# LayerNorm weights of five later stages spread by one-hot products instead of broadcast transfers; the last two LayerNorms spread over 128 partitions

**Trace summary.** How to read it: one execution, slowest core, us unless ns; L and a number is a source line. 1 busy time by engine, 2 the same in 40 slices (tenths; PEclk the granted TensorE clock), 3 DMA queues, 4 the chain that set the end, 5 groups by cost and what they waited for, 6 DMA issues and landing times.

```text
span 848.1 us, 11561 instructions; the slowest of 8 cores (842.4 to 848.1 us)
## 1 busy us (share of the span) xinstructions
PE 812.2 (96%) x4916; PEld 628.2 (74%) x4916; DVE 573.5 (68%) x639; ACT 392.6 (46%) x420; POOL 33.4 (4%) x36
## 2 busy tenths in 40 slices
PE   6999999999999999969999999999999999999984
PEld 5999999999988888848768866555655556666541
DVE  3988888888654323896675459888898888851113
ACT  5654554555432222155543446777667775710000
POOL 0100000000000000251000000000000000000000
PEclk9999999999999999999999999999999999999997
DMA  8523322233374223634436599999999999999991
GB/s 264 173 94 126 106 100 100 100 117 131 102 248 148 100 87 105 199 124 154 150 115 204 153 343 327 341 350 345 332 332 345 344 346 318 335 341 338 342 333 52
DMA packets 27427, 183.71 MB, mean 217 GB/s; under 512 B 3356, under 2 KB 3484, under 8 KB 7152
## 3 DMA queue, kind: packets, MB, share of 16 engines
q1 hardware_dynamic: 26080, 178.92, 62.8%
q0 software_dynamic: 1296, 4.05, 1.7%
HBM read 182.70 MB, written 0.26 MB: 216 GB/s over the span
## 4 chain that ended last, share of the span: by engine, by line
PE 77%; issue 10%; DVE 8%; ACT 3%; POOL 1%; DMA 1%; SPq 0%; POOLq 0%; DVEq 0%; ACTq 0%
PE ps L550 23%; PE ps L551 23%; PE ps L552 23%; DVE w_lo L1562 1%; PE ps L967 1%; DMA xn<-x_tokens 1%; PE ps L561 1%; POOL rstd L2111 1%; DVE stats L1603 1%; PE ps L859 1%; PE ps L1035 1%; DVE xn L1600 1%; POOL w_lo L2119 1%; DVE T_lo L1647 1%; DVE xn L1618 1%
## 5 line engine op out<-in xcount | busy, mean ns | idle before, releaser
L1562 DVE TENSOR_TENSOR w_lo<-raw_more,w_hi 128x2048 fp32r<-128x2048 f32 x41 | 93.9, 2291 | 13.9 <-ACT w_hi L1205 13.7
L1562 DVE TENSOR_TENSOR w_lo<-raw,w_hi 128x2048 fp32r<-128x2048 f32 (+1 forms) x35 | 80.1, 2289 | 21.8 <-ACT w_hi L1205 21.7
L550 PE MATMUL ps<-T_hi,left_hi 128*128 128x256 f32 x320 | 89.6, 280 | 1.1 <-issue 0.5
L551 PE MATMUL ps<-T_lo,left_hi 128*128 128x256 f32 x320 | 89.3, 279 | 0.0
L550 PE MATMUL ps<-w_hi,xo_hi 128*66 128x512 f32 x224 | 89.1, 398 | 0.0
L551 PE MATMUL ps<-w_lo,xo_hi 128*66 128x512 f32 x224 | 88.3, 394 | 0.0
L552 PE MATMUL ps<-w_hi,xo_lo 128*66 128x512 f32 x224 | 88.0, 393 | 0.0
L550 PE MATMUL ps<-B_hi,left_hi 128*128 128x256 f32 x304 | 85.7, 282 | 0.0
L551 PE MATMUL ps<-B_lo,left_hi 128*128 128x256 f32 x304 | 85.4, 281 | 0.0
L1205 ACT ACTIVATE w_hi<-raw_more 128x2048 fp32r<-128x2048 f32 x41 | 78.4, 1911 | 13.5 <-PE ps L552 13.5
L1205 ACT ACTIVATE w_hi<-raw 128x2048 fp32r<-128x2048 f32 (+1 forms) x35 | 64.3, 1837 | 29.2 <-PE ps L552 19.4
(11 more groups left out here) (247 smaller groups left out, 1655.5 us busy)
## 6 DMA issues: line engine op xcount, KB each, us to landing
raw<-stream SPq DMA_DIRECT2D x57, 1024.0 KB, 6.9
raw_more<-stream SPq DMA_DIRECT2D x56, 1024.0 KB, 16.5
raw_block<-stream SPq DMA_DIRECT2D x39, 1024.0 KB, 15.9
raw_freed<-stream SPq DMA_DIRECT2D x6, 1024.0 KB, 31.8
raw<-stream SPq DMA_DIRECT2D x6, 768.0 KB, 4.4
xn<-x_tokens SPq DMA_DIRECT2D x8, 512.0 KB, 7.8
raw_block<-stream SPq DMA_DIRECT2D x2, 576.0 KB, 14.6
raw<-stream SPq DMA_DIRECT2D x2, 512.0 KB, 9.8
```

Of the source, the lines that this page charges most:

```text
L550: pe.matmul(dst, left[0], right[0], start=first, stop=False, **more)
L551: pe.matmul(dst, left[0], right[1], start=False, stop=False, **more)
L1562: dve.tensor_tensor(lo[:, cut], raw[RAW_SLOT[u]][:, cut], hi[:, cut], ALU.subtract).then_inc(w_lo_done, 1)
```

**Starting point.**

- time, median of 3 runs: 852.95 us (851.98 to 853.28)
- the profiled execution's own time: 849.91 us
- its span, slowest core (all cores): 848.1 us (842.4 to 848.1)
- busy: PE / DVE / ACT / POOL: 812.2 / 573.5 / 392.6 / 33.4 us
- mean granted TensorE clock of the cores: 0.993 to 0.996
- DMA share, 470 to 490 us / 490 to 510 us: 0.62 / 1.00
- DMA share, 790 to 810 us / 835 to 848.1 us: 0.99 / 0.09
- LayerNorm 4 begins / FFN 4's first product / LayerNorm 5 begins: 758.83 / 767.04 / 838.92 us
- PE's waits for weight units in FFN 4, together: 11.1 us

**Task.**

```python
# x: (1, 512, 1024) float32; D_FF = 2816, two layers, alpha = 4 ** 0.25
for layer in range(2):
    f1 = swiglu(x, ffn_w_gate[layer, 0], ffn_w_up[layer, 0], ffn_w_down[layer, 0])
    x = layer_norm(alpha * x + 0.5 * f1, ln_g[layer, 0], ln_b[layer, 0])     # stages 0 and 3
    m = attention_group_mixer(...) if layer % 2 == 0 else short_conv_mixer(...)
    x = layer_norm(alpha * x + m, ln_g[layer, 1], ln_b[layer, 1])            # stages 1 and 4
    f2 = swiglu(x, ffn_w_gate[layer, 1], ffn_w_up[layer, 1], ffn_w_down[layer, 1])
    x = layer_norm(alpha * x + 0.5 * f2, ln_g[layer, 2], ln_b[layer, 2])     # stages 2 and 5

def swiglu(x, w_gate, w_up, w_down):
    return (silu(x @ w_gate) * (x @ w_up)) @ w_down
```

**Modification.**

1. `gb` is loaded once, for LayerNorm 0. The weight rows of LayerNorms 1 to 5 come as one table `gains`, 20 rows of 512 (40 KB). For each LayerNorm GpSimd writes one-hot columns (`pick`), and TensorE multiplies them with the table, which puts each row on all token partitions of a PSUM bank (`place_gains`); the LayerNorm reads them there. Two or four products replace most of the `keep_clock` products of `turn_own`.
2. The memory of `gb` becomes a ninth `raw_more` slot, first filled by the first unit of FFN 2.
3. LayerNorms 4 and 5 hold columns 0 to 511 on partitions 0 to 63 and columns 512 to 1023 on partitions 64 to 127, so that each step is one instruction over 128x512; the two halves exchange their statistics. The result is turned by four 128x128 transposes instead of eight of 64 rows.
4. LayerNorms 1 to 3 take both products with g before both additions of b.
5. The last unit of the stream is loaded in two halves with semaphores of their own. Two times four `keep_clock` products are put into the last chunk of FFN 4.

```diff
-MORE = 8
+MORE = 9
-             ... 0, block[2], 1, 2, more[6], block[3], block[4], ...
+             ... 0, block[2], more[8], 1, 2, more[6], block[3], block[4], ...
+        gains = place("gains", [GAIN_ROWS, HALF], F32, ...)          # 20 x 512
+        pick = place("pick", [GAIN_ROWS, 4, R], F32, ...)
+        pick_split = place("pick_split", [GAIN_ROWS, 2, P], F32, ...)
-        more_at = [..., more_left_at, cst_at + 4 * C_MIXER]
+        more_at = [..., more_left_at, cst_at + 4 * C_MIXER, gb_at]
-        Y_BANKS = {1: (2, 3), 2: (4, 5), 3: (4, 5), 4: (4, 5), 5: (4, 5)}
+        Y_BANKS = {1: (2, 3), 2: (4, 5), 3: (4, 5), 4: (4, 4), 5: (4, 4)}
+        GAIN_BANKS = {1: (0, 1, 4, 5), 2: (0, 1, 2, 3), 3: (0, 1, 2, 3), 4: (0, 1), 5: (0, 1)}
-        SPARE_BANK = 0
+        SPARE_BANK = 7
         def _(sp):
-            room = {..., U_FFN2 + 3: (s_done, HEADS), ...}
+            room = {..., U_FFN2: done(U_UKV), U_FFN2 + 4: (s_done, HEADS), ...}
+                if u == UNITS - 1:
+                    for cut, part in zip(FIRST_CUTS, last_in):
+                        sp.dma_start(raw[s][:, cut], stream[u, :, cut]).then_inc(part, 16)
         def _(pe):
+            def place_gains(k):
+                pe.wait_ge(pick_ready, k)
+                if k < SPLIT_STAGE:
+                    for j in (0, 2, 1, 3):
+                        pe.matmul(ps[0:R, GAIN_BANKS[k][j], :], pick[:, j, :], gains[:], start=True,
+                                  stop=True).then_inc(gains_placed, 1)
+                else:
+                    for j in range(2):
+                        pe.matmul(ps[:, GAIN_BANKS[k][j], :], pick_split[:, j, :], gains[:], start=True,
+                                  stop=True).then_inc(gains_placed, 1)
             def turn_own(k):
-                keep_clock(18 if n == R else 28)
+                place_gains(k)
+                keep_clock(2)
...
+            def turn_split(k):
+                place_gains(k)
+                keep_clock(13)
+                pe.wait_ge(x_done, TT + 2 * k)
+                for kt in range(KT // 2):
+                    mm = pe.transpose(ps[:, TURN_BANK, kt * P:(kt + 1) * P], xn[:, 0, kt * P:(kt + 1) * P], ident)
+                mm.then_inc(turned, 2)
             def last_ffn():
                 def down(i):
                     last = i == CHUNKS - 1
+                    if last:
+                        place_gains(5)
...
+                        if last:
+                            pe.wait_ge(last_in[f], 16)
...
+                        if i == CHUNKS - 1:
+                            keep_clock(4)
                         gate_up(a[i], i, 0)
...
+                        if i == CHUNKS - 1:
+                            keep_clock(4)
                         gate_up(b[i], i, 4)
         def _(act):
+            def swap_stats(k):
+                act.wait_ge(half_stats, k - SPLIT_STAGE + 1)
+                act.activation(stats[OWN:P, 1, :], stats[0:OWN, 0, :], ACT.Copy).then_inc(stats_swapped, 1)
-            copy_high(4)
-            turn_own_hi(4)
+            swap_stats(4)
+            turn_split_copy(4)
         def _(dve):
             def close_own(k, scale):
                 norm_stats(TT + k - 1, ROWS[k], 0, Y_BANKS[k], scale, k)
-                norm_apply(TT + k - 1, ROWS[k], 0, k)
+                for half, cut in enumerate(halves()):
+                    dve.wait_ge(gains_placed, 4 * (k - 1) + half + 1)
+                    step(dve.scalar_tensor_tensor(xn[rows_, 0, cut], xn[rows_, 0, cut], mean_var[rows_, 0:1],
+                                                  ps[rows_, GAIN_BANKS[k][2 * half], :], ALU.subtract, ALU.mult))
+                settle()
+                dve.wait_ge(rstd_ready, TT + k)
+                for half, cut in enumerate(halves()):
+                    dve.wait_ge(gains_placed, 4 * (k - 1) + 2 + half + 1)
+                    dve.scalar_tensor_tensor(xn[rows_, 0, cut], xn[rows_, 0, cut], rstd[rows_, :],
+                                             ps[rows_, GAIN_BANKS[k][2 * half + 1], :], ALU.mult,
+                                             ALU.add).then_inc(x_done, 1)
+            def close_split(k, scale):
+                xs = xn[:, 0, 0:HALF]
+                dve.wait_ge(y_done, 2 * TT + 2 * k)
+                step(dve.scalar_tensor_tensor(xs, xs, ALPHA / scale, ps[:, Y_BANKS[k][0], :], ALU.mult, ALU.add))
+                dve.bn_stats(stats[:, 0, :], xs).then_inc(half_stats, 1)
+                step(dve.tensor_copy(stats[0:OWN, 1, :], stats[OWN:P, 0, :]))
+                dve.wait_ge(stats_swapped, k - SPLIT_STAGE + 1)
+                step(dve.bn_aggr(mean_var[:], stats[:].rearrange("p a b -> p (a b)")))
+                dve.tensor_scalar(veps[:], mean_var[:, 1:2], LN_EPS / scale ** 2, None, ALU.add).then_inc(var_ready, 1)
+                step(dve.scalar_tensor_tensor(xs, xs, mean_var[:, 0:1], ps[:, GAIN_BANKS[k][0], :], ...))
+                dve.wait_ge(rstd_ready, TT + k)
+                dve.scalar_tensor_tensor(xs, xs, rstd[:], ps[:, GAIN_BANKS[k][1], :], ...).then_inc(x_done, 2)
-            close_own(4, 1.0)
+            close_split(4, 1.0)
         def _(pool):
-            def load_gb(stage, rows_n):
-                pool.dma_start(gb[0:rows_n, 0, :], ln_g[stage].partition_broadcast(rows_n)).then_inc(gb_full, 16)
-                pool.dma_start(gb[0:rows_n, 1, :], ln_b[stage].partition_broadcast(rows_n)).then_inc(gb_full, 16)
+            def pick_rows(k):
+                if k > 1:
+                    pool.wait_ge(gains_placed, ...)
+                rows_ = ident[0:GAIN_ROWS, 4 * (k - 1):4 * k]
...
-                load_gb(k, ROWS[k])
+            pool.wait_ge(cq_ready, 1)
+            pool.wait_ge(ckv_ready, TT + 1)
+            pool.dma_start(gains[:], ln_rows).then_inc(rows_in, 16)
+            pool.wait_ge(rows_in, 16)
+            for k in range(1, OWN_STAGES + 1):
+                pick_rows(k)
```

More of the change, by code:

```diff
@@ L43 @@
 ALPHA = 4.0 ** 0.25
+OWN_STAGES = 5
+GAIN_ROWS = 4 * OWN_STAGES
+SPLIT_STAGE = 4
 LN_EPS = 1e-5
@@ L112, in raw_slots @@
     slot += list(block)
-    slot += [0, 1, 2, block[1], block[4], 0, 1, 2, more[6], more[4], 0, block[2], 1, 2, more[6], block[3], block[4],
-             more[2], more[3], more[4], 0, block[0], more[5], block[2], more[7], more[0], more[1], block[1]]
+    slot += [0, 1, 2, block[1], block[4], 0, 1, 2, more[6], more[4], 0, block[2], more[8], 1, 2, more[6], block[3],
+             block[4], more[2], more[3], more[4], 0, block[0], more[5], block[2], more[7], more[0], more[1], block[1]]
     def by_age(slots):
@@ L206, with build_trunk @@
 POOL_LO = [U_CQ + 3, U_QSB + 1]
-def build_trunk(nc, x, stream, ln_g, ln_b, q_norm_g, kv_norm_g, taps_in, consts, out):
+def build_trunk(nc, x, stream, ln_first, ln_rows, q_norm_g, kv_norm_g, taps_in, consts, out):
     with ExitStack() as ctx:
@@ L239, in build_trunk @@
         taps = place("taps", [P, 3, KT], F32)
+        gains = place("gains", [GAIN_ROWS, HALF], F32, cst_at + 4 * C_MIXER + 4 * UNIT)
+        pick = place("pick", [GAIN_ROWS, 4, R], F32, cst_at + 4 * C_MIXER + 4 * UNIT + 2048)
+        pick_split = place("pick_split", [GAIN_ROWS, 2, P], F32, cst_at + 4 * C_MIXER + 4 * UNIT + 2048)
         gb_at = at[0]
@@ L302, in build_trunk @@
         pT = [place(f"pT{n}", [P, TT, PAIR, R], F32, left_at + 4224 + 2112 * n) for n in range(2)]
-        more_at = [z0 + 8 * KB * n for n in range(4)] + [spare_at, spare_at + 8 * KB, more_left_at, cst_at + 4 * C_MIXER]
+        more_at = [z0 + 8 * KB * n for n in range(4)] + [spare_at, spare_at + 8 * KB, more_left_at, cst_at + 4 * C_MIXER,
+                                                       gb_at]
         xo_hi = place("xo_hi", [P, KT, R], F32R, left_at)
@@ L325, in build_trunk @@
         hT_own = [place(f"hT_own{n}", [P, 2, OWN], F32, left_at + 4224 + 512 * n) for n in range(2)]
-        y_high = place("y_high", [P, HALF], F32, tail_at)
         raw += [place(f"raw_block{n}", [P, UNIT], F32, block_at + 8 * KB * n) for n in range(BLOCKS)]
@@ L345, in build_trunk @@
         gains_in = sem("gains_in")
+        last_in = [sem(f"last_in{n}") for n in range(2)]
         first_in = [sem(f"first_in{n}") for n in range(2)]
@@ L348, in build_trunk @@
         gb_full = sem("gb_full")
+        rows_in = sem("rows_in")
+        pick_ready = sem("pick_ready")
+        gains_placed = sem("gains_placed")
+        half_stats = sem("half_stats")
+        stats_swapped = sem("stats_swapped")
+        high_moved = sem("high_moved")
         out_stored = sem("out_stored")
@@ L446, in build_trunk @@
         ub_turned = sem("ub_turned")
-        y_high_copied = sem("y_high_copied")
         def done(u):
@@ L497, in _ @@
         def _(sp):
[L498 to L502, removed]
+            room = {U_OUT: done(U_UQ + 2), U_OUT + 1: (q_turned, 1), U_OUT + 3: (s_done, GROUP), U_FFN2: done(U_UKV),
+                    U_FFN2 + 4: (s_done, HEADS), U_FFN2 + 5: (mla_pv_done, GROUP), U_FFN2 + 6: done(U_VSB + 1),
```

(112 more changed lines are left out.)

**Forecast.** The weight stream was taken to bound the end, then TensorE's pace: LayerNorm 5 some 8 us earlier and 2.5 us shorter, 10.5 to 11.5 us, taken as 12. Predicted 841 us, 836 to 846 in 8 of 10 cases.

**Outcome.** Faster: a run takes 0.64% less time than it did.

| | before | after |
|---|---|---|
| time, median of 5 runs each | 851.98 us (851.73 to 853.28) | 847.83 us (843.78 to 849.33) |
| ratio, 95% interval | | 0.9936 (0.9923 to 0.995) |
| the profiled execution's own time / span of its slowest core | 849.91 / 848.1 us | 843.78 / 842.0 us |
| spans of its cores | 842.4 to 848.1 us | 838.6 to 842.0 us |
| mean granted clock of its cores | 0.993 to 0.996 | 0.987 to 0.994 |

Faster by 0.64%, some 5 us where 12 were forecast; the range of 836 to 846 us is missed. Over the five runs the fastest core of a run spans 838.3 to 840.1 us and the slowest 842.0 to 847.5 us, with mean granted clocks of 0.982 to 0.994; in the profiled execution of the kernel before they are 0.993 to 0.996.

A forecast was written before the change was run, and what follows sets the result against it.

The forecast's parts named there:

- the sum that the prediction added up: Whole kernel: LayerNorm 5 begins some 8 us earlier and is 2.5 us shorter; 10.5 to 11.5 us in all.
- waits for the stream are worse in other executions: Unprofiled executions: the stream's waits are probably a little worse than in the profile, so 12 us was taken.
- The stream bounds the end, and ends some 11 us earlier.: Weight stream from about 482 us: LayerNorm 2 to 5 broadcasts free 8.6 us, the new slot about 3 us.
- Then TensorE's own pace binds, with some 3 us of added products in the last chunk.: Last FFN: at 5.59 us a chunk the last down product ends near 829.4 us, 9.5 us earlier, before added products.
- Each split LayerNorm is 2.5 us shorter.: LayerNorms 4 and 5: of 6.5 us four steps of 0.7 us go, small statistics exchanges come; 2.5 us gained each.
- LayerNorms 1 to 3 cost 0.3 us more each, for the new order of the steps.: LayerNorms 1 to 3: the first half is ready later, some 0.3 us lost in each, within 4 us of added costs.
- The strongest way to the other side, that freed bytes bring no faster stream,: Cores share memory, so no faster stream; 4 us added TensorE work against 2.5 us gained: about 854.5 us; slower 0.05.

**Why the forecast was too low: the step that failed is the fill, not the stream.**

The main cause of the measured outcome is that TensorE's clock falls to its lower level at LayerNorms 1 to 3, where the change puts gain products on 20 rows in place of `keep_clock` products on 128. This costs 6 to 8 us: the same gain products padded with zero rows from 20 to 128 rows, and nothing else changed, took 839.64 us, a ratio of 0.9840 to the kernel before, where the change had 0.9915 on that chip and 0.9936 at its first measurement. It nearly cancels the relief of the weight stream, which is worth 8.2 us: with the clock kept, putting the broadcasts back and taking the slot away raised the ratio from 0.9840 to 0.9936. The kernel with neither the relief nor the fall thus has the ratio (0.9936) that the change itself had at first.

The forecast of 841 us is near the time of the padded kernel. Part of that nearness may be luck: on that chip most cores of the kernel before ran at a mean granted clock of 0.974 to 0.981, and no trace shows where they lost it. Between the profiled executions the slowest core spans 848.1 us before and 837.6 us padded, 10.5 us less, which is the lower end of the sum that the prediction added up (10.5 to 11.5); that waits for the stream are worse in other executions, for which it went to 12, was not shown.

- *The stream bounds the end, and ends some 11 us earlier.* Right. In the traces its last bytes land at 820.7 to 824.5 us after the change and at 830.6 to 835.1 us before, and TensorE waits for no unit in FFN 4 any more. But this is not "as much as TensorE waited for it", as the prediction has it: the slowest core waited 5.7 us for units, and most of the rest of its 9.5 us went to a lower clock at the end (granted 0.50 from 835 to 839 us), where its last two down products took 2.93 and 3.68 us instead of 1.89 and 1.94. The sum went by TensorE's pace, so it holds. How much of the relief is the slot and how much the broadcasts was not shown: undoing the slot alone made no difference, but only on a chip where TensorE came too late for the weights to matter.
- *Then TensorE's own pace binds, with some 3 us of added products in the last chunk.* Right. Carried on from the trace before without waits FFN 4 would take 62.4 us; it takes 66.0 us on every core, 3.6 us more, for the gain products of LayerNorm 5 and two `keep_clock` groups.
- *Each split LayerNorm is 2.5 us shorter.* Nearly: 2.4 us at LayerNorm 4 (8.21 to 5.84 us to the next product), 2.1 us at the end (9.17 to 7.09).
- *LayerNorms 1 to 3 cost 0.3 us more each, for the new order of the steps.* This step failed: it priced the order alone, got its sign wrong, and had no term for the clock. With the clock up they are 0.2 us shorter to the next product (7.01 to 6.83, 6.92 to 6.74, 7.01 to 6.79 us). In the changed kernel they took up to 9.46 us, and the slow clock runs on into the next products, so that LayerNorm 1 to LayerNorm 4 took 252.7 to 257.1 us on the eight cores, where 251.6 to 251.8 us were had before and 251.1 us are had with 128 rows.
- *What was overlooked.* The diff replaces 16 of 18 `keep_clock` products by four gain products, and the prediction puts this at nothing. By time it is nothing: 3.65 us of filling for 3.7 (16 of the 18 that took 4.18). That the fill's purpose is the clock, and that a product with 20 of 128 rows might not serve it, was not asked. The trace shows it: on the slowest core TensorE is busy 10.00 of 10.00 us at LayerNorm 1, and the granted clock is 0.66 over these ten, 0.50 over their middle. The kernel before, with its `keep_clock` products there cut to 20 rows and all else left, had the same fall.
- *The Trainium skill* on this ("TensorE: Matmul & The Clock Gate", Part 1) describes a gate that passes half or all of the clock by how busy TensorE has been, and tells of idle gaps as what lets it fall. The trace agrees on the two levels (0.50 and 1.00) and not on the idleness: there was none. Part 3 of the same page of the Trainium skill says that "If K<128 or M<128, most of the 128×128 array sits idle", of throughput; the padded kernel shows that the idle rows count for the clock as well (1.00 at all three LayerNorms).
- *Why it was more than the mean.* A core is hit at one or two of the LayerNorms, in a second trace of the changed kernel one core at all three; which differs by core and run, while the metric is the slowest of eight. In the profiled execution the cores lost 1.6 to 6.0 us between LayerNorm 1 and LayerNorm 4 against 251.1. Over five runs the cores' spans reach from 838.3 us (clock 0.994) to 847.5 us (clock 0.982); with 128 rows the cores of one execution lie within 2.2 us (835.4 to 837.6).
- *The strongest way to the other side, that freed bytes bring no faster stream,* did not come about: the stream ended some 10 us earlier.

**What to carry to other kernels.**

A product that fills TensorE's waiting time has a purpose besides its result: before replacing it, compare not only its time but how much of the array it uses, and look at the granted clock by stage afterwards, since a busy engine does not show the fall. Short contractions can be padded with zero rows: the four gain products took 3.60 us on 128 rows and 3.65 on 20, with the clock up. And where the slowest core counts, an effect that hits some cores more than others is paid at nearly its worst (here 6.0 us, where the cores of that execution lost 1.6 to 6.0), so the spread of the cores' spans is the first place to look for it.

**What the runs showed of the hardware that was not expected.**

- Back-to-back products on 20 rows let the clock fall to 0.50 though TensorE, and in one case its weight loads, were busy without a gap. The 108 added rows that keep it at 1.00 hold only zeros, in both operands, so for this fall the number of rows counts and not the values in them.
- The rows cost no time: 3.60 us for the four products on 128 rows, 3.65 on 20 at the full clock. The Trainium skill ("TensorE: Matmul & The Clock Gate", Part 2) says of the weight load that the row count does not matter for its timing. The trace nearly agrees: a weight load of these products took 133 ns on 20 rows and 138 ns on 128.
- One of the chips granted all its cores less through long stretches of dense products, at another level than the fall above: 0.81, here in the kernel of 128 rows on core 0. In the traces from the other chips the same level stands only on four cores of one execution of the changed kernel.

```profile
820.00:822.00 2.00, 2.00 (x10) 0.64 (x8) 0.42 (x1) 0.26 (x1) 0.00 (x0) 0.81 1.02 369
822.00:824.00 2.00, 2.00 (x17) 1.01 (x13) 0.00 (x0) 0.00 (x0) 0.00 (x0) 0.81 1.00 324
```

The kernel before took 866.14 us there and 851.98 and 853.26 us elsewhere, and the relief of the stream was worth 0.16% (0.9968 to 0.9952, with intervals that overlap) instead of 1%: with TensorE slowed ahead of FFN 4 and in it, nearly all weights come in time anyway. What such a chip measures of a transfer's price does not hold for the others.
